# Memory projections of a two-layer decoder: layer 0's values first, token tile by token tile, from half slots

### What does this kernel compute?

```python
def memory_attention(q_mem, mem, w_mem_kv):
    kv = mem.astype(q_mem.dtype) @ w_mem_kv        # (256, 1024) @ (1024, 512), one weight per layer
    k = kv[..., :MEM_DIM].reshape(B, M, MEM_HEADS, HEAD_DIM)
    v = kv[..., MEM_DIM:].reshape(B, M, MEM_HEADS, HEAD_DIM)
    s = jnp.einsum('bshd,bmhd->bhsm', q_mem, k).astype(jnp.float32) * HEAD_DIM ** -0.5
    p = jax.nn.softmax(s, axis=-1).astype(v.dtype)
    return jnp.einsum('bhsm,bmhd->bshd', p, v).reshape(B, S, MEM_DIM)

def reference(...):
    for l in range(DEPTH):
        h = rmsnorm(x, g_mix[l])
        ...                                        # input projection, mixing, memory_attention, output projection
        ...                                        # RMSNorm, SwiGLU (dense in layer 0, 8 experts in layer 1)
    return rmsnorm(x, g_final)
```

### What does the change do?

Layer 0's weights come in four half slots (4 of 8 feature blocks each), values before keys. TensorE turns memory tile 0, multiplies it with both value halves, then turns tile 1 and does the same; then come layer 0's keys by halves, in banks 4 and 3, and layer 1 as before. The norm of `x` on ScalarE moves behind the splits of the first five slots and the copy of layer 0's values.

```diff
-    for l in range(2):
-        add("mem_kv", w["w_mem_kv"][l], 0, 8, 0, 256)
-        add("mem_kv", w["w_mem_kv"][l], 0, 8, 256, 256)
+    for n0 in (256, 0):
+        for k0 in (0, 4):
+            add("mem_kv", w["w_mem_kv"][0], k0, 4, n0, 256)
+    for n0 in (0, 256):
+        add("mem_kv", w["w_mem_kv"][1], 0, 8, n0, 256)
...
             for s, (src, k0, kt, n0, n) in enumerate(slots):
-                if s == 1:
+                if s == 2:
                     sp.dma_start(H[:, 1, :], mem[0, P:2 * P, :]).then_inc(mem_in[1], 16)
-                if s == 2:
+                if s == 4:
...
             turn(range(0, 1))
-            split_to(1)
+            split_to(2)
             turn(range(1, TT))
-            split_to(2)
+            split_to(3)
             act.wait_ge(const_in, 16)
             act.wait_ge(ones_in, 1)
+            split_to(5)
+            proj(2, vm[:, 0, :, :], ps[:, 5, :].rearrange("p (t n) -> p t n", t=TT))
             norm(x_in, (16, 16))
-            for l in range(2):
-                proj(2 * l + 1, kmT[:, l, :, :], ps[:, 4 + 2 * l, :].rearrange("p (m s) -> p m s", m=2))
-                proj(2 * l + 2, vm[:, l, :, :], ps[:, 5 + 2 * l, :].rearrange("p (t n) -> p t n", t=TT),
-                     ahead=3 - l)
+            act.wait_ge(slot_used, 4)
+            nc.scalar.activation(kmT[:, 0, 0, :], ps[:, 4, 0:S], ACT.Copy)
+            nc.scalar.activation(kmT[:, 0, 1, :], ps[:, 3, 0:S], ACT.Copy).then_inc(proj_out, 1)
+            split_to(6)
+            proj(5, kmT[:, 1, :, :], ps[:, 6, :].rearrange("p (m s) -> p m s", m=2), ahead=2)
+            proj(6, vm[:, 1, :, :], ps[:, 7, :].rearrange("p (t n) -> p t n", t=TT), ahead=2)
             turn()
...
             turn(range(0, 1))
-            split_to(1)
+            split_to(2)
             turn(range(1, TT))
-            split_to(2)
+            split_to(5)
             norm(h_ready, 1)
-            split_to(4 + 2)
+            split_to(a + 2)
             turn()
...
             pe.wait_ge(ident_in, 16)
-            turn()
-            for l in range(2):
-                mark(feature_major(halves(4 + 2 * l), P))
-
+            held = []
+            for t in range(TT):
+                turn(range(t, t + 1))
+                ts = slice(P * t, P * t + P)
+                for i in range(2):
+                    if t == 0:
+                        held.append(take())
+                    hi, lo = held[i]
+                    pe.wait_ge(turn_lo, 2 * t + i + 1)
+                    for kk in range(KT // 2):
+                        k = KT // 2 * i + kk
+                        ins = three(halves(5)[t], act_hi[:, k, ts], act_lo[:, k, ts], hi[:, kk, :], lo[:, kk, :],
+                                    k == 0, k == KT - 1)
+                    if t == TT - 1:
+                        mark(ins)
+            for i in range(2):
                 hi, lo = take()
-                for t in range(TT):
-                    for k in range(KT):
-                        ts = slice(P * t, P * t + P)
-                        ins = three(halves(5 + 2 * l)[t], act_hi[:, k, ts], act_lo[:, k, ts], hi[:, k, :], lo[:, k, :],
+                for m in range(2):
+                    c = slice(P * m, P * m + P)
+                    for kk in range(KT // 2):
+                        k = KT // 2 * i + kk
+                        ins = three(ps[:, 4 - m, 0:S], hi[:, kk, c], lo[:, kk, c], act_hi[:, k, :], act_lo[:, k, :],
                                     k == 0, k == KT - 1)
                 mark(ins)
+            mark(feature_major(halves(6), P))
...
+            pe.wait_ge(proj_out, 2)
             turn()
```

More of the change, by code:

```diff
@@ L562, in unit_square @@
                                          accum_out=hss[:, DH * t + h:DH * t + h + 1]).then_inc(diff_sqs, 1)
+            a = first["in_a"]
             turn(range(0, 1))
-            split_to(1)
+            split_to(2)
             turn(range(1, TT))
-            split_to(2)
+            split_to(3)
             act.wait_ge(const_in, 16)
             act.wait_ge(ones_in, 1)
+            split_to(5)
+            proj(2, vm[:, 0, :, :], ps[:, 5, :].rearrange("p (t n) -> p t n", t=TT))
             norm(x_in, (16, 16))
-            for l in range(2):
-                proj(2 * l + 1, kmT[:, l, :, :], ps[:, 4 + 2 * l, :].rearrange("p (m s) -> p m s", m=2))
-                proj(2 * l + 2, vm[:, l, :, :], ps[:, 5 + 2 * l, :].rearrange("p (t n) -> p t n", t=TT),
-                     ahead=3 - l)
+            act.wait_ge(slot_used, 4)
[4 more added lines that the diff above has]
+            proj(6, vm[:, 1, :, :], ps[:, 7, :].rearrange("p (t n) -> p t n", t=TT), ahead=2)
             turn()
-            split_to(4 + 3)
-            a = first["in_a"]
+            split_to(a + 3)
             act.wait_ge(one_row, 1)
@@ L1527, in _ @@
             pe.wait_ge(ident_in, 16)
-            turn()
-            for l in range(2):
-                mark(feature_major(halves(4 + 2 * l), P))
-                hi, lo = take()
-                for t in range(TT):
-                    for k in range(KT):
-                        ts = slice(P * t, P * t + P)
-                        ins = three(halves(5 + 2 * l)[t], act_hi[:, k, ts], act_lo[:, k, ts], hi[:, k, :], lo[:, k, :],
+            held = []
[14 more added lines that the diff above has]
+            for i in range(2):
+                hi, lo = take()
+                for m in range(2):
[3 more added lines that the diff above has]
+                        ins = three(ps[:, 4 - m, 0:S], hi[:, kk, c], lo[:, kk, c], act_hi[:, k, :], act_lo[:, k, :],
                                     k == 0, k == KT - 1)
                 mark(ins)
+            mark(feature_major(halves(6), P))
+            hi, lo = take()
+            for t in range(TT):
+                for k in range(KT):
+                    ts = slice(P * t, P * t + P)
+                    ins = three(halves(7)[t], act_hi[:, k, ts], act_lo[:, k, ts], hi[:, k, :], lo[:, k, :],
+                                k == 0, k == KT - 1)
+            mark(ins)
+            pe.wait_ge(proj_out, 2)
             turn()
```

### What does the profiler show before the change?

The page is one execution under the profiler, slowest core; times in us unless marked ns, Lnnn a source line. Parts: engine busy times, 40 slices in busy tenths (PEclk is TensorE's granted clock), DMA queues, the critical chain, the costliest instruction groups (busy, mean ns, idle before and its releaser), DMA issues.

```text
span 1486.3 us, 19760 instructions
## 1 busy us (share of the span) xinstructions
PE 1439.1 (97%) x7418; PEld 1216.3 (82%) x7418; DVE 1146.0 (77%) x941; ACT 960.7 (65%) x883; POOL 24.3 (2%) x40
## 2 busy tenths in 40 slices
PE   7899999999998799999999999999999999999996
PEld 7787899998887688888888888888888888888885
DVE  4465544546765798899889889879889988988985
ACT  5644443345664676777686787777677768677773
POOL 1000100000000200000000000000000000000000
PEclk9999999999999899999999999999999999999999
DMA  9633665555432599999989989999999998998991
GB/s 300 231 114 129 233 234 176 195 201 180 144 105 79 217 383 393 380 330 395 393 318 388 396 324 383 396 331 377 394 374 336 395 392 311 389 396 325 380 396 40
DMA packets 204357, 440.42 MB, mean 296 GB/s; under 512 B 9233, under 2 KB 43185, under 8 KB 204305
## 3 DMA queue, kind: packets, MB, share of 16 engines
q1 hardware_dynamic: 201008, 428.37, 78.8%
q0 software_dynamic: 3296, 11.33, 2.2%
HBM read 430.76 MB, written 8.91 MB: 296 GB/s over the span
## 4 chain that ended last, share of the span: by engine, by line
PE 91%; DVE 4%; ACT 3%; issue 1%; DMA 0%; SPq 0%; DVEq 0%; ACTq 0%
PE ps L1474 28%; PE ps L1476 28%; PE ps L1475 28%; PE ps L2019 2%; ACT w_hi L502 1%; DVE w_lo L915 1%; PE ps L1556 1%; PE ps L1583 1%; PE ps L1989 1%; PE ps L1990 0%; DMA raw<-in_w_mem_kv_dram 0%; PE ps L1965 0%; PE ps L2013 0%; PE ps L1567 0%; DVE act_lo L928 0%
## 5 line engine op out<-in xcount | busy, mean ns | idle before, releaser
L1396 DVE TENSOR_TENSOR e_wlo<-raw,e_whi 128x2048 fp32r<-128x2048 f32 x336 | 751.0, 2284 | 89.6 <-ACT e_whi L849 89.6
L849 ACT ACTIVATE e_whi<-raw 128x2048 fp32r<-128x2048 f32 x336 | 620.8, 1916 | 39.3 <-PE ps L1476 39.2
L1474 PE MATMUL ps<-e_whi,act_hi 128*128 128x512 f32 x1344 | 529.0, 394 | 2.0 <-DVE act_lo L1352 1.5
L1476 PE MATMUL ps<-e_wlo,act_hi 128*128 128x512 f32 x1344 | 523.9, 390 | 0.0
L1475 PE MATMUL ps<-e_whi,act_lo 128*128 128x512 f32 x1344 | 523.1, 389 | 0.0
L1474 PEld LDWEIGHTS ps<-e_whi,act_hi 128*128 128x128 f32 x1344 | 252.4, 188 | 54.5 <-issue 3.0
L1476 PEld LDWEIGHTS ps<-e_wlo,act_hi 128*128 128x128 f32 x1344 | 252.3, 188 | 53.4
L1475 PEld LDWEIGHTS ps<-e_whi,act_lo 128*128 128x128 f32 x1344 | 252.5, 188 | 50.7
L915 DVE TENSOR_TENSOR w_lo<-raw,w_hi 128x2048 fp32r<-128x2048 f32 (+2 forms) x68 | 148.6, 2197 | 126.3 <-ACT w_hi L502 126.2
L502 ACT ACTIVATE w_hi<-raw 128x2048 fp32r<-128x2048 f32 (+2 forms) x68 | 124.2, 1839 | 51.5 <-PE ps L1476 49.1
L854 ACT ACTIVATE act_hi<-ps 128x512 fp32r<-128x512 f32 x56 | 33.5, 599 | 183.8 <-PE ps L2019 183.7
(11 more groups left out here) (246 smaller groups left out, 1026.2 us busy)
## 6 DMA issues: line engine op xcount, KB each, us to landing
raw<-in_w_exp_gate_dram SPq DMA_DIRECT2D x112, 1024.0 KB, 8.0
raw<-in_w_exp_up_dram SPq DMA_DIRECT2D x112, 1024.0 KB, 8.8
raw<-in_w_exp_down_dram SPq DMA_DIRECT2D x112, 1024.0 KB, 9.5
raw<-in_w_dense_gate_dram SPq DMA_DIRECT2D x11, 1024.0 KB, 5.3
raw<-in_w_dense_up_dram SPq DMA_DIRECT2D x11, 1024.0 KB, 5.4
raw<-in_w_dense_down_dram SPq DMA_DIRECT2D x11, 1024.0 KB, 6.0
raw<-in_w_out_dram SPq DMA_DIRECT2D x8, 1024.0 KB, 5.1
raw<-in_w_in_a_dram SPq DMA_DIRECT2D x7, 1024.0 KB, 9.9
```

The costliest lines, as they stand in the source:

```text
L849: nc.scalar.activation(e_whi[:, (s - NPRE) % E_SPLIT, :], raw[:, s % RAW, :], ACT.Copy)\
L1396: nc.vector.tensor_tensor(e_wlo[:, r, :], raw[:, s % RAW, :], e_whi[:, r, :].bitcast(F32), ALU.subtract).then_inc(lo_ready, 1)
L1474: nc.tensor.matmul(dst, l_hi, r_hi, start=start, stop=False)
L1476: return nc.tensor.matmul(dst, l_hi, r_lo, start=False, stop=stop)
```

### What were the times without the change?

| what | value |
|---|---|
| median of three runs | 1488.0 us |
| the profiled execution: time, span | 1488.08 us, 1486.3 us |
| busy share of the span: PE, DVE, ACT | 97%, 77%, 65% |
| chain that ended last: PE's share | 91% |
| memory tile 0 rounded by ScalarE | second half 7.08 to 7.68 us |
| norm of `x` on ScalarE | table load from 14.18, last root 19.64 to 19.93 us |
| ScalarE's copy of layer 0's keys, of its values | 25.27 us, 27.45 us |

### What was expected?

TensorE was taken to bound the memory-product stretch; -3.0 (earlier start) + 1.4 (transposes) + 0.7 (wait) + 0.2 (late split) gave some -0.7 to -1 us of 1488.0, so 1487.0 us, range 1484.0 to 1489.8.

### Did it help?

New time over old: 0.9986, so close to no change.

| | before | after |
|---|---|---|
| median, 20 runs each | 1486.59 us (1485.31 to 1488.82) | 1484.66 us (1482.76 to 1487.48) |
| ratio, 95% interval | | 0.9986, [0.998, 0.9993] |
| profiled execution: time, span | 1488.08, 1486.3 us | 1484.69, 1482.9 us |
| busy share: PE, DVE, ACT | 97%, 77%, 65% | 97%, 77%, 65% |

The change is 0.14% faster, about 2.1 us (1.0 to 3.0); the two medians are 1.9 us apart. The two profiled executions are 3.4 us apart, more than the medians, since the one of the kernel before (1488.08) lies near the top of its 20 times.

A forecast was written before the change was run, and what follows sets the result against it.

The forecast's parts named there:

- The first product near 10.0, 3.0 us earlier: Start of the memory products: half slots shorten the split before TensorE's first product, from 12.98 to near 10.0, 3.0 us earlier.
- Tile 1's transposes, 1.0 to 1.9, and a wait of 0.5 to 1.0, come onto the path: Behind tile 0's 24 matmuls: transposes formerly in idle time cost 1.0 to 1.9, the wait for rounding 0.5 to 1.0.
- About as many slow products: Start of the memory products: some 28 matmuls at 0.213 us instead of 0.117 before, about as many expected after.
- The prediction's rival: Wait before tile 1's matmuls keeps some 20 more slow, 2 us; late last split adds another; 1489.5, no separate chance.
- The late split of layer 1's values adds a wait of 0.6: Before the last memory product: VectorE's split part ends near 32, TensorE is free since 31.4, so it waits 0.6.
- Everything behind hangs on this chain, so it should reach the end: After the memory projections: the gain of some 0.7 to 1 us should carry through to the kernel's end.
- within 0.2%: Whole kernel: time changes by no more than 0.2% either way, chance 0.75.

### Why the predicted time held within its range, and where its account of the gain failed

**What the measured outcome comes from.** The changed kernel took 1484.66 us against 1486.59 (ratio 0.9986, interval 0.998 to 0.9993). In the traces the beginning, which the change is about, gives almost nothing: the last copy of the memory projections comes at 38.38 us instead of 38.70, and in a second trace of the same kernel at 39.20. The main cause in the traces is where TensorE's granted clock falls to half, and nearly all of their 3.4 us lies at two such places: 1.26 in layer 0's mixing and 1.7 between the end of layer 1's mixing and its first expert. Each trace of either kernel has a stretch of 3.4 us at half clock, 0.50, in layer 0's mixing. In the kernel before it begins at 69.7, behind the memory scores, on the path; in the changed one at 53.2 and 54.0, behind the gate matmuls, where TensorE later waits anyway. Unchanged work between the last memory copy and a fixed operation of VectorE near 141 takes 103.10 and 103.09 us in two traces before, 101.84 and 101.86 after: 1.25 us. With 16 extra transposes that kept TensorE busy ahead of its first product, the kernel before had no such stretch and took 101.88 for the same work. This shows the price of the place; it does not show why the clock falls at another place in the changed kernel, nor that the change is what moves it.

**"The first product near 10.0, 3.0 us earlier."** It came at 10.44, and at 11.32 in the second trace. The step between the first tile's landing and the first product was 4.84 us, against the 4.9 that the forecast comes to; the landing was later. The first memory tile landed at 5.60, 6.49, 5.66 and 5.79 us in the four traces with half slots, and at 5.10, 5.18, 5.25 and 5.20 in the four with full slots. That tile is issued at 1.2 in both kernels; what differs is what is issued behind it. This term was missing, some 0.4 to 1.3 us.

**"Tile 1's transposes, 1.0 to 1.9, and a wait of 0.5 to 1.0, come onto the path."** Both lay in these ranges: 1.03 and 0.97. With both tiles turned first the memory projections ended 0.5 us earlier (37.87), though the first product came 1.1 later. The token-tile order itself therefore costs half a microsecond once slots are halved; with full slots the order made the end of the projections 2.45 us later and the kernel slower, 1489.32 us against 1486.17.

**"About as many slow products"**, with some 28 before: the pace of 0.213 holds for 25 products before and 24 after. It is read from their starts, as the profile's clock column reads 1.00 there. The prediction's rival, that the wait ahead of tile 1 would bring some 20 slow ones more, did not occur: behind that wait the products start 0.12 apart. Holding the products back until 13.69 changed that little, keeping TensorE busy before them removed all but the first. The Trainium skill, "TensorE: Matmul & The Clock Gate", section "Part 1: The HAM clock gate", says that "the default state is throttled, and activity releases the throttle"; the trace agrees, with starts 0.12 apart from the second product on after the extra transposes and 0.213 without.

**"The late split of layer 1's values adds a wait of 0.6."** The split was as late as forecast (VectorE done at 32.27 against "near 32"), but TensorE was itself 0.8 later than the 31.4 that was forecast, 0.4 of it from the later start, and began its last memory product at 32.32 with a wait of only 0.1. With both tiles turned first, where TensorE was earlier, that wait was 1.07.

**"Everything behind hangs on this chain, so it should reach the end"** is the step that failed. The forecast took the path behind the projections as fixed, so that 0.7 to 1 us at 38 us would be 0.7 to 1 at the end. The granted clock of the stretch 66 to 80, 0.88 in the kernel before, stood in the trace and was not in the sum. In the first pair of traces the beginning gave 0.32, this stretch 1.26, and the rest of the span about 1.8, together the 3.4 us between the two spans.

The 1.8, too, can be placed. Two unchanged operations of VectorE, one in layer 1's mixing and one at the first expert weights, in the kernel before and then in the changed one:
```profile
448.12 0.69 DVE L962 TENSOR_REDUCE small<-ps 128x2 f32<-128x512 f32 x1 [0.69 <-PE ps L1558]
...
508.23 4.49 DVE L1396 TENSOR_TENSOR e_wlo<-raw,e_whi 128x2048 fp32r<-128x2048 f32 x2 [2.54 <-ACT e_whi L849]
```
```profile
446.43 0.69 DVE L968 TENSOR_REDUCE small<-ps 128x2 f32<-128x512 f32 x1 [0.68 <-PE ps L1586]
...
504.85 4.49 DVE L1402 TENSOR_TENSOR e_wlo<-raw,e_whi 128x2048 fp32r<-128x2048 f32 x2 [2.54 <-ACT e_whi L855]
```
At the first the changed kernel leads by 1.69 us, at the second by 3.38, which is what it leads by at the end. Between them the clock is at half in several stretches. Before, 455 to 465 and 483 to 504:
```profile
455.00:465.00 10.00, 8.95 (x33) 7.20 (x33) 5.21 (x19) 4.81 (x16) 0.00 (x0) 0.66 0.01 2
...
483.00:504.00 21.00, 14.02 (x75) 11.18 (x76) 13.65 (x46) 8.64 (x13) 4.90 (x5) 0.67 0.22 81
```
After:
```profile
455.00:465.00 10.00, 9.05 (x38) 7.48 (x37) 5.83 (x16) 3.77 (x9) 0.00 (x0) 0.83 0.01 2
...
483.00:504.00 21.00, 15.07 (x83) 12.82 (x84) 13.31 (x45) 10.07 (x11) 7.52 (x7) 0.76 0.45 143
```
By these columns (0.66, 0.67, 0.83, 0.76) TensorE was at half clock for some 21 us before and some 14 after. In the second trace of the changed kernel the same two operations stand 1.7 us closer together than before, and in that of the kernel before as far apart as in its first. How much each of these stretches costs was not isolated.

**The range and the chances.** 1484.66 lies inside 1484.0 to 1489.8, near its low end, and within 0.2% was the likeliest case. That the time held is in part luck: the forecast started from 1488.0, the median of three runs, and 20 runs put the kernel before at 1486.59; and of about 2 us gained the beginning, on which the whole sum rests, gave 0.3 in the traces. The size of the gain was under-forecast in the first set (0.7 to 1 against about 2). In a second set on one chip the same kernel took 1486.7 against 1486.33, ratio 0.9996 [0.9987, 1.0005], which is as small as the forecast. The spread within one kernel goes with the clock: among the changed kernel's 20 runs the five with a mean granted clock of 0.993 average 1483.3 us, the four at 0.989 or 0.990 average 1487.0.

**What stays open.** Why the clock falls behind the gate matmuls in all four traces with half slots and not in the four with full slots. One trace each speaks against the earlier start (with the start held back until 13.69 it began at 56.9, still behind the gate matmuls) and against the token-tile order (with both tiles turned first it began at 52.2; with full slots in that order at 71.6, behind the scores). What these runs leave together is the half slots, the order of the norm on ScalarE and the keys of layer 0 in two banks; these were not tried apart.

What TensorE does just before does not decide it alone. The eight gate matmuls and the wait behind them take 1.96 and 1.13 us in all eight traces, and the clock falls behind them in four. The four scores and the wait behind them take 0.70 and 2.36 us in the kernel before with and without the 16 extra transposes, and the clock falls behind them only without. With one or two traces of each kernel, a rival therefore stands: not the work of the change but the moment, to tenths of a microsecond, at which these stretches meet the clock's control. The same page of the Trainium skill, in the same section, says that the control's observation is free-running, does not restart with a kernel, and that its effect varies from run to run. No run here shows such a counter; the range of 3 to 5.6 us within each kernel's runs, going with the mean granted clock, would fit it.

### What carries over to other kernels?

When an early stretch is rearranged, check first where the traces show a lowered granted clock further on: a change of 0.3 us at the beginning was accompanied by 1.25 us from where one half-clock stretch fell. A half-clock stretch cost nothing where TensorE had to wait for another engine afterwards, and 1.0 to 1.3 us on the path, so look at what stands behind each stretch in which TensorE has little to do. An earlier start bought by putting a turn-round and its rounding between the first products gave back most of what it brought: 2.5 us earlier at the first product, 0.3 at the end of the projections.

### What did the runs show of the hardware that had not been expected?

- The load of the first memory tile, issued at 1.2 us, landed later when two half loads of 512 KB were issued behind it than when one of 1 MB was: 5.60 to 6.49 against 5.10 to 5.25, four traces each. The mechanism was not looked into.
- Sixteen transposes of the identity in TensorE's idle time made the whole program 2.8 us faster (1.5 to 4.0): 2.3 by the faster first products, 1.2 by the half-clock stretch in layer 0's mixing that did not come, less what came later.
- The half-clock stretch has the same length, 3.4 us, in all seven traces that have it in the first 150 us, and begins within 0.6 us of TensorE's return to dense work behind the eight small matmuls or the four scores and their wait. The same matmuls with the same wait passed without it in four of eight traces, so they are a place where the clock can fall, and not a sign that it will.
